# Feed-forward down projection of a two-layer decoder: seven quadrant products for both pairs of column blocks, and corner sums kept by accumulating DMAs

### What does this kernel compute?

```python
def rms_norm(x, g):
    return x * lax.rsqrt(jnp.mean(x * x, axis=-1, keepdims=True) + EPS) * g

def causal_depthwise_conv(x, w, b):          # three taps along the tokens
    y = lax.conv_general_dilated(x, w[:, None, :], window_strides=(1,), padding=[(CONV_W - 1, 0)],
                                 dimension_numbers=('NWC', 'WIO', 'NWC'), feature_group_count=C)
    return y + b

def conv_gated_ffn(x, w_up, conv_w, conv_b, w_down):
    gu = x @ w_up                            # 2048 -> 2 x 5632
    gate, up = gu[..., :D_FF], gu[..., D_FF:]
    gate = causal_depthwise_conv(gate, conv_w, conv_b)
    return (jax.nn.silu(gate) * up) @ w_down # 5632 -> 2048

for i in range(2):
    h = h + mixer(h)                         # pooling and latent attention, not touched
    h = h + conv_gated_ffn(rms_norm(h, norm_ffn_g[i]), w_up[i], conv_w[i], conv_b[i], w_down[i])
    gate = jax.nn.sigmoid(rms_norm(h, norm_ple_g[i]) @ w_ple_gate[i])
    h = h + (p[i] @ w_ple[i]) * gate
```

### What was edited?

Each unit from the second on is cut into two phases of 15 half chunks: eight of the gate and seven products for blocks 0 and 1; then eight of the up part and seven products for blocks 2 and 3. The plain blocks go. The seven products of a phase stand in a row behind its eight long halves and use the PSUM banks that the phase does not use for x. The T sums are made twice in a unit, once for each phase. Of the seven results of a phase, DVE adds three straight into `h`; ACT copies the other four to a staging tile in SBUF, and POOL issues four DMAs of 128x512 that add them to that phase's corner sums, once the fourth chunk of the next phase has landed. The third convolution tap with the bias goes from DVE to ACT. The end of the up part (`up_sum`, `gated`) of a unit is worked at the start of the next. The loop has one unit a turn, nine turns, and the last unit stands behind it. There are eight corner sums in place of four, folded by DVE in the last unit and in the plain down blocks behind it. S gets tiles of its own in place of a part of `xb`.

```diff
 T_BANKS = 4
-ACC_UNIT = 6
-JOB_UNIT = 12
-TURN_UNITS = 2
+ACC_UNIT = 2
+JOB_UNIT = 4
 CORNERS = 7
+TAKES, KEEPS = 4, 3
 ROWS_JOBS = 5
 P_JOBS = 4
...
@@ -141,12 +141,10 @@
     LKT = LORA // P
     PKT = D_POOL // P
     UNIT_CHUNKS = 3 * (KT // 4)
-    UNIT_HALVES = 2 * UNIT_CHUNKS + CORNERS - 4
+    UNIT_HALVES = 2 * UNIT_CHUNKS + 2 * (CORNERS - 4)
+    PHASE = UNIT_HALVES // 2
     EXTRA = plan["extra"]
     HALVES = 2 * CHUNKS + EXTRA
...
+        with ExitStack() as early:
+            stage = sb("stage", [P, 2, TAKES, BLK], scope=early)
...
+            s_hi = sb("s_hi", [P, 4, 2, P], F32R, scope=early)
+            s_lo = sb("s_lo", [P, 4, 2, P], F32R, scope=early)
...
+        sums = ((corner_b[:, 0], corner_b[:, 1], corner_b[:, 2], corner_b[:, 3]),
+                (corner_3[:, 0], corner_3[:, 1], corner_3[:, 2], corner_4[:, :]))
         LAT_Q, LAT_KV = 0, LKT
         DIFF = 2 * LKT
...
+        BY_ROW = tuple((k, f) for k in range(2) for f in range(4))
+        BY_BANK = ((0, 3), (0, 0), (0, 1), (1, 3), (1, 0), (1, 1), (0, 2), (1, 2))
+        T_ORDER = (T1, T3, T2, T4)
+        TAKEN = (B11, T1, T3, T2, T4)[0:TAKES]
+        KEPT = (B21, B22, T4)[0:KEEPS]
+        FORM_IN = {B11: (0, 0), B21: (0, 1), B22: (1, 1), T1: (0, 0), T3: (1, 0), T2: (1, 1), T4: (0, 1)}
+        Q_CHUNK = (5, 4)
+        PHASE_CHUNKS = 6
         def raw_half(n):
             if n >= UNIT_HALVES:
...
+                def load_unit(l, u, v):
+                    for second in range(2):
+                        for k in range(4):
+                            load_at(l, v, PHASE_CHUNKS * second + k,
+                                    (rows(w_up, l, 4 * k, 4, u * BLK + D_FF * second, BLK), CHUNK, BLK))
+                        for q in (1, 0):
+                            load_at(l, v, PHASE_CHUNKS * second + Q_CHUNK[q],
+                                    (rows(w_down, l, v * 4, 4, (2 * second + q) * BLK, BLK), CHUNK, BLK))
                 c = gate_up(l, 0, c)
...
+                with sp.Fori(1, UNITS - 1) as u:
+                    load_unit(l, u, u - 1)
+                load_unit(l, UNITS - 1, UNITS - 2)
...
@@ -662,12 +695,28 @@
                 block_ready(pool, l, BL["ffn"])
                 pool.dma_start(p_tok[:, :, :], p_v[bass.ds(l, 1)].rearrange("l p t n -> p (l t) n")).then_inc(
                     p_landed, 16)
+                pool.memset(corner_b[:, :, :], 0.0).then_inc(corners_zero, 1)
                 pool.memset(corner_3[:, :, :], 0.0).then_inc(corners_zero, 1)
                 pool.memset(corner_4[:, :], 0.0).then_inc(corners_zero, 1)
-                pool.wait_ge(g_hi, UNITS * l + UNITS)
-                pool.tensor_tensor(xa[1][:, 0:4, :], conv[:, :, :], xa[0][:, 0:4, :].bitcast(F32),
-                                   ALU.subtract).then_inc(g_lo, 1)
+                pool.wait_ge(corners_zero, 3 * l + 3)
+                def products_added(v, second):
+                    p1, p7, p6, p5 = sums[second]
+                    c = CH["ffn"] + 2 * (KT // 4) + PHASE_CHUNKS * (second + 1) + 3
+                    pool.wait_ge(raw_landed[c % RAW_SLOTS], l * (CHUNKS // RAW_SLOTS * 16)
+                                 + v * (UNIT_CHUNKS // RAW_SLOTS * 16) + (c // RAW_SLOTS * 16 + 16))
+                    for i, dst in enumerate((p1, p5, p7, p6)):
+                        pool.wait_ge(staged, taken(l, v, second, i + 1))
+                        pool.sem_inc(stage_seen, 1)
+                        pool.dma_start(dst, stage[:, second, i, :], accum_op=ALU.add).then_inc(added, 16)
+                    pool.wait_ge(added, 16 * TAKES * phases(l, v, second))
+                    pool.sem_inc(stage_free, 1)
+                with pool.Fori(1, UNITS - 1) as u:
+                    products_added(u - 1, 0)
+                    products_added(u - 1, 1)
+                products_added(UNITS - 2, 0)
+                products_added(UNITS - 2, 1)
                 pool.wait_ge(sq_done, TT * (3 * N_BLK * l + SQ + 2 * N_BLK + 2))
...
+                def tap_2(u):
+                    act.wait_ge(gate_step, 3 * UNITS * l + 3 * u + 3)
+                    for ft in range(4):
+                        copy(conv[:, ft, :], gate_f[:, ft, :], ACT.Identity,
+                             bias=prm[:, bass.ds(4 * u + (BIAS + ft), 1)],
+                             scale=prm[:, bass.ds(4 * u + (TAP[2] + ft), 1)]).then_inc(tap_done, 1)
...
+                def unit(u, v, ends):
                     def go(a, b):
                         for n in range(a, b):
-                            split_u(l, w, i, n + AHEAD)
+                            split_u(v, n + AHEAD)
+                    def take(second, k, bank, scale=1.0):
+                        halves_used(act, l, M_UNIT + PHASE * second + FORM_AT + k, v)
+                        if k == B11:
+                            act.wait_ge(stage_free, phases(l, v, second))
+                        copy(stage[:, second, TAKEN.index(k), :], bank, ACT.Copy, scale=scale).then_inc(staged, 1)
+                    up_low(u - 1, lambda: halves_used(act, l, M_UNIT - 1, v))
                     go(0, 2)
-                    halves_used(act, l, m0 - 1, w)
                     act.wait_ge(g_done, UNITS * l + u)
                     copy(gt[0][:, :, :], conv[:, :, :], ACT.Copy).then_inc(g_hi, 1)
-                    go(2, 7)
-                    act.wait_ge(s_step, made(l, w, i, 4))
-                    copy(s_hi.rearrange("p c k s -> p (c k s)"), up_f[:, :, :].rearrange("p a s -> p (a s)"),
+                    go(2, 5)
+                    act.wait_ge(s_step, 4 * (UNITS - 1) * l + 4 * v + 4)
+                    copy(s_hi[:, :, :, :].rearrange("p c k s -> p (c k s)"), up_f[:, :, :].rearrange("p a s -> p (a s)"),
                          ACT.Copy).then_inc(s_split_hi, 1)
-                    go(7, 9)
-                    for k in range(2):
-                        halves_used(act, l, m0 + 7, w)
-                        copy(gate_f[:, 2 * k:2 * k + 2, :], acc[k][:, :, S:2 * S], ACT.Copy).then_inc(gate_lo, 1)
-                    go(9, 13)
-                    act.wait_ge(conv_done, UNITS * l + u + 1)
-                    copy(gate_f[:, :, :], conv[:, :, :], ACT.Silu).then_inc(silu_done, 1)
-                    go(13, 17)
-                    halves_used(act, l, m0 + 15, w)
-                    act.wait_ge(s_split_lo, (UNITS - 1) * l + u)
-                    copy(up_f[:, :, :], tps[:, :, S:2 * S], ACT.Copy).then_inc(up_lo, 1)
-                    go(17, UNIT_HALVES)
...
+                        go(29, 30)
+                        take(1, T2, acc[0][:, 1, :])
+                        return
+                    go(23, 24)
+                    up_low(u, lambda: halves_used(act, l, M_UNIT + PHASE + 7, v))
+                    go(24, 25)
+                    take(1, B11, acc[0][:, 0, :])
+                    go(25, 26)
+                    act.wait_ge(g_done, UNITS * l + UNITS)
+                    copy(xa[0][:, 0:4, :], conv[:, :, :], ACT.Copy).then_inc(g_hi, 1)
+                    go(26, 28)
+                    take(1, T1, acc[1][:, 1, :])
+                    go(28, 29)
...
-                def corner(i, k, half):
-                    slot = (CH["ffn"] + 4 * (KT // 4) + i * UNIT_CHUNKS + k) % RAW_SLOTS
-                    return raw[:, slot, half * HALF:(half + 1) * HALF]
-                def t_sum(w, i, k, dst, a, b):
+                def t_sum(v, second, k):
+                    c = CH["ffn"] + 2 * (KT // 4) + PHASE_CHUNKS * second
+                    b11, b21, b12, b22 = (raw[:, (c + Q_CHUNK[q]) % RAW_SLOTS, a * HALF:(a + 1) * HALF]
+                                          for q in range(2) for a in range(2))
+                    c += Q_CHUNK[1]
                     if k == 1:
-                        c = CH["ffn"] + 4 * (KT // 4) + i * UNIT_CHUNKS + 1
                         dve.wait_ge(raw_landed[c % RAW_SLOTS], l * (CHUNKS // RAW_SLOTS * 16)
-                                    + w * (LOOP_CHUNKS // RAW_SLOTS * 16) + (c // RAW_SLOTS * 16 + 16))
+                                    + v * (UNIT_CHUNKS // RAW_SLOTS * 16) + (c // RAW_SLOTS * 16 + 16))
                     else:
-                        dve.wait_ge(t_made, made(l, w, i, k - 1))
+                        dve.wait_ge(t_made, made(l, v, second, k - 1))
+                    dst, a, b = ((b11, b12, b11), (b12, b22, b12), (b22, b22, b11), (b21, b21, b22))[k - 1]
                     dve.tensor_tensor(dst, a, b, ALU.subtract).then_inc(t_made, 1)
...
+                def corners_summed(second, k):
+                    p1, p7, p6, p5 = sums[second]
+                    dst, src = ((p6, p1), (p7, p6), (p6, p5), (p5, p7))[k]
+                    if k == 0:
+                        dve.wait_ge(stage_free, phases(l, UNITS - 2, second) + 2)
+                    else:
+                        dve.wait_ge(corner_folded, 8 * l + 4 * second + k)
+                    dve.tensor_tensor(dst, dst, src, ALU.add).then_inc(corner_folded, 1)
```

(271 more changed lines are left out.)

194 lines of the change are left out of this document (98 added, 96 removed).

### Where does the old version spend its time?

The page is one execution under the profiler, slowest core; times in us unless marked ns, Lnnn a source line. Parts: engine busy times, 40 slices in busy tenths (PEclk is TensorE's granted clock), DMA queues, the critical chain, the costliest instruction groups (busy, mean ns, idle before and its releaser), DMA issues.

```text
span 2154.3 us, 32719 instructions
## 1 busy us (share of the span) xinstructions
PE 2141.7 (99%) x11526; PEld 1859.3 (86%) x11526; DVE 1707.6 (79%) x2192; ACT 1125.1 (52%) x1422; POOL 50.4 (2%) x114
## 2 busy tenths in 40 slices
PE   9999999999999999999999999999999999999998
PEld 8898888888888888888898988888888888888886
DVE  5797569888889888897557875788888889888964
ACT  6556445554555544555554664445544545544554
POOL 2000000000000000000000000000000000000011
PEclk9999999999999999999999999999999999999999
DMA  8645555546555546555556455555556555556562
GB/s 269 213 139 174 178 200 188 182 158 233 205 204 178 182 166 234 197 192 195 173 183 182 138 176 176 201 203 176 186 177 234 195 197 176 183 185 234 176 216 97
DMA packets 233323, 406.75 MB, mean 189 GB/s; under 512 B 14828, under 2 KB 50268, under 8 KB 233096
## 3 DMA queue, kind: packets, MB, share of 16 engines
q1 hardware_dynamic: 231976, 402.72, 55.0%
q0 software_dynamic: 512, 1.76, 0.2%
q10 hardware_dynamic: 736, 1.07, 0.1%
HBM read 403.42 MB, written 2.10 MB: 188 GB/s over the span
## 4 chain that ended last, share of the span: by engine, by line
PE 97%; ACT 1%; DVE 1%; issue 1%; POOL 0%; POOLq 0%; DVEq 0%; ACTq 0%
PE acc L2082 16%; PE tps L2082 16%; PE acc L1901 12%; PE acc L1903 12%; PE acc L1902 12%; PE tps L2092 9%; PE acc L2092 9%; PE tps L1902 3%; PE tps L1903 3%; PE tps L1901 3%; PE acc L1988 1%; PE tps L1958 1%; ACT sq_h L773 0%; DVE h L1536 0%; DVE xb_lo L1193 0%
## 5 line engine op out<-in xcount | busy, mean ns | idle before, releaser
L996 ACT ACTIVATE w_hi<-raw 128x1024 fp32r<-128x1024 f32 x540 | 559.2, 1058 | 536.3 <-PE acc L2092 116.6
L1566 DVE TENSOR_TENSOR w_lo<-raw,w_hi 128x1024 fp32r<-128x1024 f32 x540 | 650.2, 1225 | 161.5 <-ACT w_hi L996 149.8
L1181 DVE TENSOR_TENSOR w_lo<-raw,w_hi 128x1024 fp32r<-128x1024 f32 (+1 forms) x288 | 342.0, 1211 | 143.2 <-ACT w_hi L722 137.6
L722 ACT ACTIVATE w_hi<-raw 128x1024 fp32r<-128x1024 f32 (+2 forms) x287 | 290.2, 1044 | 179.5 <-PE acc L1903 126.3
L2082 PE MATMUL acc<-xa,w_hi 128*128 128x512 f32 x1536 | 366.0, 391 | 0.0
L2082 PE MATMUL tps<-xa,w_hi 128*128 128x512 f32 x1536 | 361.2, 390 | 0.0
L2082 PEld LDWEIGHTS tps<-xa,w_hi 128*128 128x128 f32 x1536 | 285.3, 188 | 57.2
L2082 PEld LDWEIGHTS acc<-xa,w_hi 128*128 128x128 f32 x1536 | 283.7, 188 | 56.2 <-DVE h L1521 0.4
L1902 PE MATMUL acc<-w_hi,xb_lo 128*128 128x512 f32 x640 | 249.0, 389 | 0.0
L1901 PE MATMUL acc<-w_hi,xb_hi 128*128 128x512 f32 x560 | 220.5, 394 | 0.4 <-ACT pw L1072 0.4
L1903 PE MATMUL acc<-w_lo,xb_hi 128*128 128x512 f32 x560 | 218.1, 389 | 0.0
(11 more groups left out here) (262 smaller groups left out, 2651.1 us busy)
## 6 DMA issues: line engine op xcount, KB each, us to landing
raw<-in_w_up SPq DMA_DIRECT2D x176, 1024.0 KB, 5.0
raw<-in_w_down SPq DMA_DIRECT2D x88, 1024.0 KB, 5.0
raw<-in_w_out SPq DMA_DIRECT2D x32, 1024.0 KB, 5.0
raw<-in_w_ple_gate SPq DMA_DIRECT2D x32, 1024.0 KB, 5.1
raw<-in_w_in SPq DMA_DIRECT2D x21, 1024.0 KB, 5.4
raw<-in_w_ukv SPq DMA_DIRECT2D x8, 1024.0 KB, 5.5
raw<-in_w_in SPq DMA_DIRECT2D x8, 864.0 KB, 4.8
raw<-in_w_uq SPq DMA_DIRECT2D x6, 1024.0 KB, 5.7
```

Source lines behind the costliest of these rows:

```text
L722: copy(w_hi[:, half_of(m), 0:n], raw[:, c % RAW_SLOTS, at:at + n], ACT.Copy).then_inc(hi_done, 1)
L996: copy(w_hi[:, half_of(m), :], raw[:, c % RAW_SLOTS, half * HALF:(half + 1) * HALF], ACT.Copy).then_inc(hi_done, 1)
L1181: dve.tensor_tensor(w_lo[:, half_of(m), 0:n], raw[:, c % RAW_SLOTS, at:at + n], w_hi[:, half_of(m), 0:n].bitcast(F32), ALU.subtract).then_ ...
L1566: dve.tensor_tensor(w_lo[:, half_of(m), :], raw[:, slot, half * HALF:(half + 1) * HALF], w_hi[:, half_of(m), :].bitcast(F32), ALU.subtract ...
```

### What were the times without the change?

| What | Value |
|---|---|
| Measured time, median of 3 runs | 2156.09 us (2156.04 to 2156.51) |
| The profiled execution's own time | 2156.12 us |
| Its span in the trace | 2154.3 us |
| PE busy | 2141.7 us, 99% |
| DVE busy | 1707.6 us, 79% |
| ACT busy | 1125.1 us, 52% |
| POOL busy | 50.4 us, 2% |
| Chain that ended last | PE 97%, ACT 1%, DVE 1%, issue 1% |
| DMA, mean over the span | 189 GB/s |

### What did the forecast say?

PE was taken to bound the kernel where the change acts. 2156.1 - 26.6 (matmuls) + 6 (turns) + 3 (plain down blocks) = 2138.5 us; predicted 2138 us, range 2129 to 2163.

### Faster or slower?

Change in run time: +1.2%.

| What | Before | After |
|---|---|---|
| Measured time, median | 2156.24 us (2156.04 to 2156.51, 4 runs) | 2183.15 us (2179.16 to 2184.47, 4 runs) |
| Span of the profiled execution | 2154.3 us | 2182.7 us |
| PE busy | 2141.7 us, 99% | 2134.0 us, 98% |
| DVE busy | 1707.6 us, 79% | 1788.8 us, 82% |
| ACT busy | 1125.1 us, 52% | 1298.4 us, 59% |

The kernel became slower: the ratio is 1.0122 (95% interval 1.0104 to 1.0139), 27 us, where 18 us less was forecast. The range ended at 2163 us.

A forecast was written before the change was run, and what follows sets the result against it.

The forecast's parts named there:

- What PE saves: Matmuls of the units: six of 0.222 us go from each of 20 units, 1.33 us a unit, 26.6 us in all.
- What DVE and ACT get: Load per unit of 63.1 us: DVE 3.7 us more, 59.4; ACT some 10 us more, near 42; both fit, tightly.
- The turns between phases: PE asks within 2 us for banks ACT has just to empty: 0.15 us waiting in each of 40 phases, 6 us.
- the lead of four half chunks: Row of seven products: PE needs 9.3 us, DVE 10.6 us; this lead was said to carry the difference.
- The end of a layer: Plain down blocks: eight corner sums give DVE four more adds and four foldings, 3 us allowed in all.
- The strongest way to the other side: DMAs, T sums and product rows collide, PE waits 1 us a phase, about 2172 us; slower by over 0.2%: 0.17.

### Why was the prediction wrong?

The main cause of the slowdown is a wait at the end of each layer's feed-forward part. ACT may not touch the next stage's tiles until the last phase's accumulating DMAs have landed, and these start late. PE stops for 10.2 us in layer 0 and 9.4 us in layer 1, and then runs at half its clock for a few microseconds. With ACT's wait divided, so that only the tiles that share memory with the last phase's staging wait for it, and nothing else altered, the kernel took 2163.9 instead of 2183.2 us; with the last DMAs alone started early it took 2167.1. That is 19.3 of the 26.9 us. The other 7.7 us are left because the gain of the removed matmuls was lost as well: about two thirds of it in the looped units, where the order of DVE's work has the largest part, and the rest, and more, in the last unit of each layer.

- **What PE saves** (six matmuls of 0.222 us in each of 20 units, 26.6 us): right. They start 0.227 us apart, so it is 27.2 us. With the wait divided and the six adds into `h` of a unit reduced to 8 columns, the looped unit took 63.55 us, 1.30 less than the 64.85 of the kernel before, which is this saving. Two small errors of the prediction cancelled here: it read the unit before as 64.4 us from a count of matmuls in one window, and it gave a matmul of 256 columns 0.126 us, its busy time divided by the count, where two of them start 0.119 us apart.
- **What DVE and ACT get** (59.4 and about 42 us of a unit): right. 60.2 and 41.5 us of a window of 65.0 us are 59.7 and 41.1 of a unit of 64.45.
- **The turns between phases** (0.15 us of waiting in each of 40, 6 us, put down to banks that ACT empties): too small, and the wrong engine in the main. A looped unit lost 0.96 us in layer 0 and 1.05 in layer 1, about 0.5 a turn, 18 us in 18 looped units. What PE waits for at the turn is DVE's add of the seventh product. The prediction had itself found that DVE needs 10.6 us for a row in which PE needs 9.3, and let the lead of four half chunks carry it. That lead covers the splits only. The adds that empty banks stand in the same queue and have no lead. Moving that add ahead of one split, with the wait divided, cut a unit of layer 0 from 64.47 to 63.80 us and the time by 9.9 us. From the same kernel, narrowing ACT's copies and the DMAs to 8 columns gave 7.1 us, and narrowing DVE's adds 20.2.
- **The end of a layer** (3 us for both layers, as DVE work): this is the step that turned the sign. It counted instructions and not waits. Two things were missed. First, the kernel adds a wait of ACT for the last DMAs, because `xb_hi` lies over the staging tile; it was a line of the change. Second, PE waits in four places in the last unit and the plain block behind it, for the up part's sum, a split and two banks: 0.79, 0.79, 1.87 and 1.13 us in layer 0, and as much in layer 1. From start to start of matmuls the two last units lost 12.7 us, some of it at their turns. With the wait before the stopped transposes (21.0 us) and the low clock (4.6) that makes 38 us where the prediction had 3. Without it, an estimate from the other two terms (27 us saved, 18 lost) is a kernel 9 us faster than before.
- **The strongest way to the other side** (DVE at 94% loses its lead, 1 us in each phase, 2172 us): it named DVE rightly for the steady units, at twice the size, and did not foresee the stop that made the kernel slower.

The sum, read between the starts of matmuls in the two traces: 27 us are saved by matmuls; 18 us are lost in the looped units and 13 in the two last ones; 21 us in the plain blocks up to the transposes that were stopped, of which the two stops are 19.5; and 4.6 us by the low clock behind them (2.7 us in layer 0, with nine matmuls at 0.43 and eight transposes, and 1.9 in layer 1). That is 29 us more, against 28.4 between the spans. The marked idle times alone give less, because the view lets the modelled end of a matmul run into a wait.

### What carries over to other kernels?

Where matmuls are traded for work of the engine that feeds them, count that engine's load in the shortest stretch between two points where PE waits for it, and look at what stands in its queue ahead of the instruction that frees a bank: here it was one split of 1.2 us, and its place was worth 10 us at an unchanged load. A result that is moved to a DMA must be followed to its last reader and to every tile that shares its memory; in the loop landing times of 5.5 to 10.8 us held nothing up that the traces show, and at layer 0's end one of 13.4 us became a stop of 10.2. When buffers overlap, divide the wait by the part that is really overwritten.

### What had not been expected of the hardware

The accumulating DMAs of 256 KB each took 7.5 to 13.4 us from issue to landing at the end of layer 0, with the four issued in a row beside weight loads; issued one by one as they were staged, the shortest took 3.2 us and the longest 11.2. A stop of PE of 10 us was followed by a granted clock near a half (0.54) for about 6 us of resumed work in layer 0, while the stop of 2.9 us, with the last DMAs early, showed full-clock transposes behind it. With the wait divided three shorter waits, 1.99, 0.81 and 1.87 us within 10 us, were followed by a step of 0.43 us between matmuls, from 955.7 to 957.4 us; in the changed kernel waits of 0.79, 0.79 and 1.87 us at the same places were not. DVE's splits kept their length (1219 ns, 1225 before) although the DMA share rose from 0.57 to 0.74.
